# Layer 1 of a two-layer streaming encoder: who issues the key and value stores, and how many tiles lie between difference and value product

**Trace summary.** How to read it: one execution, slowest core, us unless ns; L and a number is a source line. 1 busy time by engine, 2 the same in 40 slices (tenths; PEclk the granted TensorE clock), 3 DMA queues, 4 the chain that set the end, 5 groups by cost and what they waited for, 6 DMA issues and landing times.

```text
span 3627.6 us, 82883 instructions; the slowest of 8 cores (3597.8 to 3627.6 us)
## 1 busy us (share of the span) xinstructions
PE 2752.3 (76%) x21336; PEld 1621.1 (45%) x21336; DVE 2396.9 (66%) x4527; ACT 2024.0 (56%) x4411; POOL 2152.7 (59%) x2922
## 2 busy tenths in 40 slices
PE   5898899878767677666888888887876666666658
PEld 2565566544333333322455555555433333333323
DVE  5555555534888888885655555554448888888884
ACT  4667666653555555553376666666445555555551
POOL 6545544412777787775455555553147888787872
PEclk8779877988898988966999999998988988888958
DMA  5311211225566766667632222222655777766646
GB/s 151 63 37 37 44 36 39 43 95 153 126 123 121 125 129 123 125 117 174 205 61 45 49 48 46 41 47 34 189 116 108 128 126 124 122 116 110 125 91 207
DMA packets 848035, 362.54 MB, mean 100 GB/s; under 512 B 657040, under 2 KB 821648, under 8 KB 847584
## 3 DMA queue, kind: packets, MB, share of 16 engines
q1 hardware_dynamic: 734816, 264.83, 33.0%
q0 software_dynamic: 103488, 58.72, 13.4%
q10 hardware_dynamic: 9280, 33.69, 2.4%
HBM read 171.05 MB, written 101.06 MB: 75 GB/s over the span
## 4 chain that ended last, share of the span: by engine, by line
PE 39%; issue 20%; DVE 18%; POOL 8%; DMA 7%; ACT 5%; DVEq 1%; SPq 0%; ACTq 0%; POOLq 0%
DVE sb_work L1119 12%; PE ps L448 11%; PE ps L598 7%; PE ps L419 6%; DMA sb_work<-sb_work 5%; POOL sb_work L1330 5%; PE ps L565 5%; PE ps L511 2%; ACT ps L865 2%; DVE sb_work L1087 2%; PE ps L652 2%; ACT sb_work L837 2%; PE ps L675 1%; PE ps L517 1%; PE ps L472 1%
## 5 line engine op out<-in xcount | busy, mean ns | idle before, releaser
L1330 POOL TENSOR_TENSOR sb_work<-sb_work 128x1024 bf16<-128x1024 f32 (+5 forms) x680 | 1106.5, 1633 | 333.8 <-DVE sb_work L1119 269.5
L1119 DVE TENSOR_TENSOR_SCAN sb_work<-ps,sb_work,sb_cf 128x512 f32<-128x512 f32 (+1 forms) x832 | 1002.1, 1263 | 210.5 <-ACT ps L865 141.3
L865 ACT ACTIVATE ps<-ps 128x1024 f32<-128x1024 f32 (+5 forms) x680 | 595.5, 876 | 764.5 <-PE ps L652 759.5
L837 ACT ACTIVATE sb_work<-ps,sb_cf 128x512 bf16<-128x512 f32 (+1 forms) x1024 | 662.2, 664 | 249.6 <-PE ps L565 244.7
L448 PE MATMUL ps<-sb_wi,sb_hT 128*128 128x512 bf16 (+1 forms) x2112 | 675.3, 412 | 26.6 <-DVE sb_qk L997 24.6
L652 PE MATMUL ps<-sb_kT,sb_q 64*128 64x512 bf16 (+4 forms) x1296 | 264.2, 398 | 394.0 <-DVE sb_work L1119 383.8
L598 PE MATMUL ps<-sb_Vb,sb_work 128*128 128x129 bf16 x4352 | 479.1, 232 | 68.5 <-ACT sb_work L837 41.3
L598 PEld LDWEIGHTS ps<-sb_Vb,sb_work 128*128 128x128 bf16 x4352 | 339.4, 103 | 394.4 <-issue 288.2
L675 PE MATMUL ps<-sb_work,sb_Vb 128*128 128x256 bf16 x2184 | 411.1, 311 | 120.0 <-DMA sb_work<-sb_work 100.7
L565 PE MATMUL ps<-sb_q,sb_kT 128*128 128x128 bf16 x4352 | 464.5, 231 | 0.0
L1119 DVE TENSOR_TENSOR_SCAN sb_work<-ps,sb_cf 128x128 f32<-128x128 f32 (+4 forms) x528 | 387.2, 779 | 35.3 <-ACT ps L865 32.2
(11 more groups left out here) (101 smaller groups left out, 3553.8 us busy)
## 6 DMA issues: line engine op xcount, KB each, us to landing
sb_work<-xp SPq DMA_DIRECT2D x64, 512.0 KB, 5.3
sb_wi<-win POOLq DMA_DIRECT2D x32, 1024.0 KB, 11.7
k0p<-sb_stg SPq DMA_DIRECT2D x128, 128.0 KB, 1.9
v0p<-sb_stg SPq DMA_DIRECT2D x128, 128.0 KB, 2.0
x1p<-sb_work ACTq DMA_DIRECT2D x32, 512.0 KB, 3.3
k1p<-sb_stg SPq DMA_DIRECT2D x128, 128.0 KB, 2.1
v1p<-sb_stg SPq DMA_DIRECT2D x128, 128.0 KB, 2.0
sb_work<-x1p SPq DMA_DIRECT2D x32, 512.0 KB, 5.4
```

Of the source, the lines that this page charges most:

```text
L837: ins = act.activation(out=o_, in_=i_, func=AF.Exp, bias=cf[:, F_BT + g * 16 + x["d"]:F_BT + g * 16 + x["d"] + 1])
L865: act.activation(out=z, in_=z, func=AF.Sigmoid, scale=-0.125).then_inc(sem["act_sg"], 1)
L1119: dve.tensor_tensor_scan(out=WW[:nq, h, cc:cc + wd][:, ::-1], data0=PS[:nq, (i % 2) * 2 + h, 0:wd][:, ::-1], data1=m_[:, ::-1], initial=1. ...
L1330: pool.tensor_tensor(out=o_, in0=w1, in1=w0, op=ALU.subtract).then_inc(sem["pool_df"], 1)
```

**Timings so far.**

| what | before |
|---|---|
| time, median of 3 (lowest to highest) | 3622.43 us (3609.96 to 3736.84) |
| the profiled execution, its own time | 3629.18 us |
| span of the profiled execution, slowest core | 3627.6 us |
| PE busy, share of the span | 2752.3 us, 76% |
| DVE busy | 2396.9 us, 66% |
| ACT busy | 2024.0 us, 56% |
| POOL busy | 2152.7 us, 59% |
| 1100 to 1700 us (first phase of layer 1): PE, DVE, ACT, POOL busy | 408.84, 495.97, 312.38, 467.89 us |
| 2700 to 3400 us (second phase of layer 1): PE, DVE, ACT, POOL busy | 475.34, 587.57, 385.12, 556.80 us |

**Computes.**

```python
def stick_breaking_core(q, k, v, q_pos, k_pos):
    z = jnp.einsum('bqhd,bkhd->bhqk', q, k) * (DH_B ** -0.5)
    before = k_pos[None, :] < q_pos[:, None]
    log_beta = jax.nn.log_sigmoid(z)
    log_keep = jnp.where(before, log_beta - z, 0.0)
    log_keep_after = lax.cumsum(log_keep, axis=3, reverse=True) - log_keep
    a = jnp.where(before, jnp.exp(log_beta + log_keep_after), 0.0)
    return jnp.einsum('bhqk,bkhd->bqhd', a, v)

# layer: h = rms_norm(x, norm_g); q, k, v, gate = split(h @ w_in)
#        o = stick_breaking_core(...); y = x + (o * silu(gate)) @ w_out
# k and v of every new frame are outputs too
```

**Change tried.** In layer 1, from the second pair of heads on, ScalarE waits for its own copy into the staging tile and issues the two stores itself; the stores of the first pair in each phase stay with SyncE. The values now come five runs behind (i-5 beside the scores of i+1), with five tiles `aT` and three tiles `a16` in the same memory. The instructions that empty the output move one run later. GpSimd waits, once for each pair of heads from the third on, for the last value product of the pair two before, ahead of its first bf16 copy.

```diff
-NA = 4
+NA, NT = 3, 5
...
-        aT = [w16(6184 + 512 * i, 6696 + 512 * i) for i in range(NA)]
+        aT = [w16(5672 + 512 * i, 6184 + 512 * i) for i in range(NT)]
...
+        def stage_out(eng, k, si, layer, g, t, n):
+
+            d = "d_stg%d" % (k % NST)
+            for which in range(2):
+                c0 = which * 128
+                in_ = stg[k % NST][:, 0:n, c0:c0 + 128] if t < 16 else stg[k % NST][:TS, 0, c0:c0 + 128]
+                eng.dma_start(out=kv_rows(si, layer, t, n, g * 128, (g + 1) * 128, which), in_=in_).then_inc(sem[d], 16)
+            C.at[(d, ("n", k))] = 32 * (k // NST + 1)
+            C.n[d] = max(C.n[d], 32 * (k // NST + 1))
...
@@ TensorE, attention1
-                    if 0 <= i - 4 < NR:
-                        values1(ph, si, i - 4, rn)
+                    if 0 <= i - 5 < NR:
+                        values1(ph, si, i - 5, rn)
...
@@ ScalarE, empty1
                     C.up("act_kv", (w, bi, i2))
+                    if g:
+                        act.wait_ge(sem["act_kv"], C("act_kv", (w, bi, i2)))
+                        stage_out(act, k, si, 1, g, bi * 4 + i2, 2 if bi < 4 else 1)
...
@@ ScalarE, attention1
-                    n = i - 5
+                    n = i - 6
...
@@ GpSimd, casts1
                 pool.wait_ge(sem["act_kv"], C("act_kv", (w, bi, i2)))
+                if g >= 2 and u == ("kv", 0, 0):
+                    pool.wait_ge(sem["pe_av"], C("pe_av", (ph, (g - 1) * len(runs1(si)) - 1)))
...
@@ GpSimd, attention1
                         if n >= NA:
-                            pool.wait_ge(sem["d_aT%d" % (n % NA)], C("d_aT%d" % (n % NA), (ph, n - NA)))
+                            pool.wait_ge(sem["d_aT%d" % ((n - NA) % NT)], C("d_aT%d" % ((n - NA) % NT), (ph, n - NA)))
...
-                    e = n - 5
+                    e = n - 6
...
@@ SyncE, turn_weights
-                for n in range(NG * len(rn) + 4):
-                    if n < NG * len(rn):
...
-                        if n >= NA:
-                            sp.wait_ge(sem["pe_av"], C("pe_av", (ph, n - NA)))
...
-                    for g, u in due[n]:
-                        unit_out(ph, si, g, u)
+                for n in range(NG * len(rn)):
+                    x = rn[n % len(rn)]
+                    nq, nk, slot = x["nq"], (x["wd"] + 127) // 128, n % NT
+                    sp.wait_ge(sem["pool_df"], C("pool_df", (ph, n)))
+                    if n >= NT:
+                        sp.wait_ge(sem["pe_av"], C("pe_av", (ph, n - NT)))
+                    sp.dma_start_transpose(out=aT[slot][:, 0:nk * 2 * nq].rearrange("p (b q) -> p b q", q=nq),
+                                           in_=a16[n % NA][:nq, 0:nk * 256]).then_inc(sem["d_aT%d" % slot], 16)
+                    C.up("d_aT%d" % slot, (ph, n), 16)
```

More of the change, by code:

```diff
@@ L279, in build_program @@
         sem = {n: es.enter_context(nc.semaphore(n)) for n in SEMS}
-        for n, k in (("d_wi", 2), ("d_x", NX), ("d_xst", NX), ("d_stg", NST), ("d_aT", NA)):
+        for n, k in (("d_wi", 2), ("d_x", NX), ("d_xst", NX), ("d_stg", NST), ("d_aT", NT)):
             for i in range(k):
@@ L409, in edge_slots, with kv_rows @@
             return tiles(norm[0]) + 6 if norm[1] == 0 else max(edge1(norm[0])) + 1
+        def kv_rows(si, layer, t, n, f0, f1, which):
+            dst = (kop, vop)[which][layer][si], (kos, vos)[which][layer]
+            if t < 16:
+                return dst[0].rearrange("(n p) f -> p n f", p=128)[:, t:t + n, f0:f1]
+            return dst[1][:, f0:f1]
+        def stage_out(eng, k, si, layer, g, t, n):
[6 more added lines that the diff above has]
+            C.n[d] = max(C.n[d], 32 * (k // NST + 1))
         def tensor_program(pe):
@@ L661, in values1 @@
                 m = g * tiles(si) + x["i"]
-                pe.wait_ge(sem["d_aT%d" % (n % NA)], C("d_aT%d" % (n % NA), (ph, n)))
+                pe.wait_ge(sem["d_aT%d" % (n % NT)], C("d_aT%d" % (n % NT), (ph, n)))
                 if x["first"]:
@@ L675, in values1 @@
                     ins = pe.matmul(PS[:, BK_AV1 + m % 2, 0:2 * nq], V,
-                                    aT[n % NA][:kw, k * 2 * nq:(k + 1) * 2 * nq], start=x["first"] and k == 0,
+                                    aT[n % NT][:kw, k * 2 * nq:(k + 1) * 2 * nq], start=x["first"] and k == 0,
                                     stop=x["last"] and k == nk - 1, skip_group_check=True)
@@ L690, in attention1 @@
                 scores1(ph, si, 0, rn)
-                for i in range(NR + 5):
+                for i in range(NR + 6):
                     if i + 1 < NR:
                         scores1(ph, si, i + 1, rn)
-                    if 0 <= i - 4 < NR:
-                        values1(ph, si, i - 4, rn)
+                    if 0 <= i - 5 < NR:
+                        values1(ph, si, i - 5, rn)
                     for g, u in end[i]:
@@ L1312, in attention1 @@
                 load_wo(ph)
-                for n in range(NR + 6):
+                for n in range(NR + 7):
                     if n < NR:
@@ L1390, in load_x @@
                 C.up("d_x%d" % slot, (ph, k), 16)
[L1392 to L1404, removed]
             def pair_out(ph, si, g, p):
@@ L1409, in pair_out @@
                 sp.wait_ge(sem["pool_k"], C("pool_k", (w, p)))
-                stage_out(STG[(w, p)], si, 0, g, ts[0], len(ts))
+                stage_out(sp, STG[(w, p)], si, 0, g, ts[0], len(ts))
             def unit_out(ph, si, g, u):
@@ L1415, in unit_out @@
                 t = u[1] * 4 + u[2]
-                stage_out(STG[(w, u[1], u[2])], si, 1, g, t, 2 if t < 16 else 1)
+                stage_out(sp, STG[(w, u[1], u[2])], si, 1, g, t, 2 if t < 16 else 1)
             def boundary(ph):
@@ L1451, in turn_weights @@
                 rn = runs1(si)
[L1452 to L1455, removed]
-                for n in range(NG * len(rn) + 4):
-                    if n < NG * len(rn):
-                        x = rn[n % len(rn)]
-                        nq, nk, slot = x["nq"], (x["wd"] + 127) // 128, n % NA
-                        sp.wait_ge(sem["pool_df"], C("pool_df", (ph, n)))
-                        if n >= NA:
-                            sp.wait_ge(sem["pe_av"], C("pe_av", (ph, n - NA)))
-                        sp.dma_start_transpose(out=aT[slot][:, 0:nk * 2 * nq].rearrange("p (b q) -> p b q", q=nq),
-                                               in_=a16[slot][:nq, 0:nk * 256]).then_inc(sem["d_aT%d" % slot], 16)
-                        C.up("d_aT%d" % slot, (ph, n), 16)
-                    for g, u in due[n]:
-                        unit_out(ph, si, g, u)
+                for n in range(NG * len(rn)):
[7 more added lines that the diff above has]
+                    C.up("d_aT%d" % slot, (ph, n), 16)
             for out, in_ in ((c16[:], c16d[:, :]), (cf[:], cfd[:, :]), (cols[:], colsd[:, :]), (lamv[:], lamd[:, :, :])):
```

**Predicted.** VectorE was taken as the tightest engine, its full scans alone holding it 1002.1 us. The terms 65 - 15 - 5 gave 45 us less, 3577 us, expected between 3525 and 3625 us 8 times in 10.

**After the run.** The kernel now needs 0.98% more time.

| what | before | after |
|---|---|---|
| time, median of 7 (lowest to highest) | 3621.54 us (3609.96 to 3736.84) | 3649.72 us (3640.70 to 3733.03) |
| ratio after to before, 95% interval | | 1.0098 [1.0069, 1.0127] |
| the profiled execution, its own time | 3629.18 us | 3640.70 us |
| first to last difference of layer 1, stream 0, mean of 8 cores | 782.0 us | 797.4 us |
| the same, stream 1 | 882.7 us | 895.0 us |

The account below looks back on a forecast made before the run.

Parts of the forecast that it names:

- The transposes are late because SyncE's queue backs up: SyncE in layer 1's attention: stores delay the transposes in its queue; removing 119 pairs frees about 118 us of queue time.
- Stalls shrink to a third, 65 us, and VectorE gets nearly all of it: TensorE's late turned weights, 100.7 us of late sigmoids: some 65 us removed, nearly all gained by VectorE, last in the chain.
- A sigmoid has roughly 1 us to spare, so I charge a seventh, 15 us: ScalarE takes over 119 times 0.99 us; slack under two scans hides most of it, leaving a 15 us charge.
- GpSimd idled 333.8 us, so it has room, and I charge 5 us: GpSimd before its difference: idle, all but 64.3 us for the scan, so three tiles instead of four cost 5 us.
- The strongest way to the other side: ScalarE's stores delay VectorE fully, three tiles hold GpSimd: 73 us more, 3695 us; slower by over 2% got 0.07.

**Why the prediction was wrong.**

The prediction was 3577 us, 45 us faster; the kernel became about 35 us slower (ratio 1.0098 [1.0069, 1.0127]). Its three terms were a gain of 65 us, from fewer stalls at late transposes, a charge of 15 us for ScalarE, which issues the stores, and one of 5 us for GpSimd, which has three tiles instead of four.

**The main cause.** The change joins one part that gains with two that cost more. "The lag" below means value products five runs behind with a fifth turned tile (`aT`, what the transposing DMA writes), the emptying of the output one run later with it. An unturned tile is `a16`, which GpSimd's difference writes and the DMA reads. "The stages" are the sum of the two attention stretches of layer 1, from the first to the last difference, in the mean of the cores. What each part changed, by the ratios to the kernel before (in us of 3620) and by the stages:

| part | in which kernel | by the ratios | by the stages |
|---|---|---|---|
| the lag | kernel before | -29 us (0.9919) | -25 us |
| three unturned tiles, not four | with the lag, stores on SyncE | +32 us (0.9919 to 1.0008) | +31 us |
| the same | with the lag, stores on ScalarE | +26 us (1.0026 to 1.0098) | +20 us |
| the same | kernel before | +14 us (1.0038) | +13 us |
| stores on ScalarE | with the lag, four unturned tiles | +39 us (0.9919 to 1.0026) | +34 us |
| the same | with the lag, three unturned tiles | +33 us (1.0008 to 1.0098) | +22 us |
| the same | kernel before | no ratio | +27 us |

So, beside the lag, the stores on ScalarE cost 22 to 39 us and the missing unturned tile 20 to 32 us, each about what the lag gives, and both together cost about 65 us (0.9919 to 1.0098). The intervals of the ratios are several us wide, that of 1.0098 from 25 to 46 us. Against the three terms, with the tile counted first and the stores second, the gain was 36 us short, the tile cost 27 us more than charged and the stores 18 us more; that makes up the 80 us between forecast and result.

**"The transposes are late because SyncE's queue backs up": this step failed.** The prediction read nine transposes in a timeline row of 18.25 us as 2.0 us each. That row is a stretch with the waits in it: the median issue is 1.23 us, and SyncE spent 527.6 us of the kernel waiting for GpSimd's difference, with nothing to do, which became 761.4 us once the stores were gone. Its waits before and after the change, one row each:

```profile
SPq L1460 <- POOL sb_work L1330: 527.6, 432, 4.3
```

```profile
SPq L1462 <- POOL sb_work L1351: 761.4, 564, 6.4
```

So the change freed a queue that had time to spare. The transposes are late where GpSimd's loads are in flight, above all the next pair's projection weights, 1 MB: in one such place the median from issue to landing was 7.8 us in the 13 us from the load on, and 2.5 to 2.7 us before and after it. The transpose for which a value product stood 3.79 us was issued right behind that load, with no store between, and landed 7.9 us later. Over all cores of the kernel before, a store alone in flight left the median at 2.7 us, a load alone made it 5.5 us and both 7.3 us, and 95.5 of TensorE's 111.5 us of waiting for transposes were behind those with a load in flight. That the load is the cause is read from these times; no run moved or split it. Moving the stores alone made TensorE's wait for transposes only 13 us shorter in the mean of the cores (98.1 against 111.5 us) and the layer-1 stages 26.5 us longer. With the lag in place the same move took 26 to 27 us off that wait (85.0 to 59.3 us with three unturned tiles, 83.2 to 56.6 us with four). That doesn't show earlier landings: beside a load and a store in flight the median was 7.5 us with the stores on SyncE and 8.8 us on ScalarE (four tiles), and TensorE, held up by late copies, asks later. The Trainium skill, "DMA: Bandwidth & Descriptors", section "Issuing engines are not separate DMA queues", says that DMAs started by ScalarE, SyncE or GpSimd run on the same 16 DMA engines and interleave, so that issuing from more engines saves only the time of issuing. The traces agree: beside a load issued by GpSimd, transposes issued by SyncE landed after 5.5 to 7.8 us instead of 2.7 us, and the stores cost an issue time wherever they stand.

**"Stalls shrink to a third, 65 us, and VectorE gets nearly all of it": this step failed in its second half.** TensorE's waits for transposes did fall by 52 us with the whole change (111.5 to 59.3 us in the mean of the cores). VectorE got none of it: its two waits before the scans, for the sigmoid and for GpSimd, rose by 14 us (238.2 to 252.6 us), as the time went into new waits for GpSimd and ScalarE. With the lag alone the step held in kind, with less than half the size: TensorE's waits fell by 28 us (to 83.2 us), VectorE's two by 33 us (to 205.3 us), and the kernel gained 29 us.

**"A sigmoid has roughly 1 us to spare, so I charge a seventh, 15 us": mis-sized.** The stores cost 33 to 39 us net by the ratios and 22 to 34 us by the stages. The slack was taken from the steady run of full scans. ScalarE also copies each finished output, and that copy frees the bank that the value product of the second next query tile needs; it came 72.7 us late behind issues (58 times), the sigmoid 25.0 us (20 times), on average 1.25 us. TensorE's waits for that copy rose from 13.1 to 45.8 us in the mean of the cores; with the lag alone they were 22.6 us. With seven eighths of those bytes left out 13 us of the cost was still there against stores on SyncE, so traffic is not the whole of it; how the rest divides is open.

**"GpSimd idled 333.8 us, so it has room, and I charge 5 us": this step failed as well.** The idle time is spread over the runs; the stalls come in bursts behind a weight load. A run takes 2.4 us (782.0 us for 320 runs), so three of them are about 7.3 us, and a transpose that lands after 8 us is later than that: GpSimd stands. Its waits for transposes went from 47.4 to 126.2 us in the mean of the cores, VectorE's for it from 65.1 to 109.5 us; a fourth tile alone brought GpSimd's back to 56.9 us and the time to 1.0026. Three tiles in the kernel of before cost only 0.0038, 14 us. I explain this by TensorE, which is stuck there at the same late transposes and hides most of it; with the lag TensorE stands less and GpSimd is the next to stand. No run shows this explanation by itself. What the runs do show is that the prices of the parts depend on one another, and the prediction set them apart.

**The strongest way to the other side** was named rightly in kind, stores without slack and three tiles that hold GpSimd back, and was given 0.07 as a slowdown of over 2%; the sum of both costs came to about 65 us of its 138, so the time ended between the two stories.

What the waits don't explain: of the 27.7 us of the stages, VectorE's two waits of the scan make 14 us, its wait for the gate's sigmoid some 5 us and its busy time in the scans 3 us. The rest I can't place.

**What to carry to other kernels.**

Before work is moved off an issuing queue, look at what that queue waits for: if it stands idle for its producer, its length is not the cause, and late landings have to be looked up beside the big loads. An engine that issues a store delays everything behind it in its stream, not only its commonest instruction. A pipeline's buffers should be counted for the burst and not for the mean, and here a tile taken from one stage to deepen the next gave back about what the deeper stage gained (29 us gained and 26 to 32 us lost); with memory found elsewhere for the tile the gain stayed whole.

**What the runs showed of the hardware.**

A pair of stores of 128 KB each holds ScalarE about as long as SyncE, 0.38 + 0.50 us against 0.52 + 0.47 us in the medians; where the next copy or sigmoid was late by it, it was late by 1.25 us on average, with ScalarE's wait for its own copy in it. A transpose from on-chip memory to on-chip memory, which touches no HBM, landed after 7.8 us in the median of one stretch while 1 MB of weights came from HBM, three times its usual 2.7 us; beside a store of 128 KB and no load the median over all cores was 2.7 us where SyncE issued the store (kernel before) and 2.9 us where ScalarE did (kernel after). A store of an eighth of the rows is not issued in an eighth of the time: 0.32 + 0.45 us.
